# A decoder trunk step on one core: output projection in two passes over token halves, block keys as the stationary operand, and gate rows spread by a single-pass matmul

## The chip, the cores and the metric

The kernel runs on one core of one Trainium2 chip. The metric is the device time of one launch in microseconds (us). The engines of the core work side by side, each through its own queue of instructions: TensorE (PE) for matmuls and transposes, VectorE (DVE), ScalarE (ACT) and GpSimd (POOL) for element work, SyncE (SP) for issuing DMAs. They wait for each other by semaphores.

## The reference, cut to what matters

Two request groups share the weights: a prompt of 512 tokens and 8 decode requests of 4 tokens (32 rows). Together they make TT = 544 token columns. There are two layers, D = 1024.

```python
def trunk_layer(x, c, pos, conv_buf, attend, recur, lw):
    sh1, sc1, g1, sh2, sc2, g2 = adaln(c, wm, bm)
    xn = rmsnorm(x, n1) * (1 + sc1) + sh1
    ... = jnp.split(xn @ wi, points, axis=-1)          # input projection
    o_c, o_s, o_w, win_state = attend(q, kv_c, kv_s, kv_w)
    ...                                                # gated attention, mLSTM heads h
    x = x + g1 * (concat([a_out, h], -1) @ wo)         # output projection, residual
    xn = rmsnorm(x, n2) * (1 + sc2) + sh2
    x = x + g2 * conv_ffn(xn, ...)                     # silu(conv3(u)) * gate @ w_down

def nsa_cmp_sel(q, cm, sb, q_pos):                     # compressed-block branch
    s = jnp.einsum('btkgd,bnkd->btkgn', qg, cm[:, :, 0]) * scale   # 8 block means for a prompt

def mlstm_chunk(state, inp):
    m_t = jnp.maximum(a, d.max(axis=2))                # running maximum of the gates
    w = jnp.einsum('btnd,bsnd->btsn', q, k) * jnp.exp(d - m_t)
```

## The kernel before, in words

All activations lie transposed: feature on the partition (8 slices of 128, `KC`), token on the free axis (`xT`, `xnT`, 544 columns). A matmul that must be close to fp32 is made of three single-pass fp32r matmuls: the rounded operand (`hiX`, `hiO`, `hiU`), and the remainder (`xnT` and the weight slab after `low`): high by high, high by low, low by high. ACT makes the high part, DVE the low part. A PSUM bank holds 512 columns, so each output chunk of 128 features uses two banks, with 272 columns each (`HALF`), and each of the three matmuls is issued once for either half, with its weights loaded anew for each.

A layer runs through these stages, each written out by hand in the queue of every engine:

- **Input projection** (L828 and its neighbours): 11 weight slabs by 5 token tiles. Beside it DVE works out the gates. `gate_max` (DVE, after tile 1 of slab 2) scans the running maximum `Grow` (4 heads x 512 tokens) and signals `gt_max`; PE waits for that in `gate_columns` (L763) after tile 2 of slab 2.
- **mLSTM heads**, h = 0 to 3 (L883 to L919, with `mod_part`, L702, of the next adaLN in between). L883 spreads head h's row of `-Grow` over 128 partitions by a fp32 matmul of 4 rows (a one-hot stationary operand); DVE adds the causal mask to it, ACT takes the exponentials `E`, DVE multiplies by the scores (L888) to `W`, and PE multiplies `W` by the values (L916, L919). In head 0, `cmp_scores` (L860) computes the compressed-block scores: 16 fp32 matmuls with 128 queries stationary and the 16 columns of the block keys `KmBD` moving.
- **Attention** loop over 32 steps, then the decode branch.
- **Output projection** (L1236): 8 chunks of 128 output features; in each, for 8 slices k, three matmuls by two halves, 48 matmuls. After each chunk DVE adds the gated result to `xT` (`residual`), ACT squares it (`square`), and PE adds the squares over partitions one chunk later (`norm_sum`, L661). `history` (L1220) turns the convolution's history beside it.
- **Norm** (`spread` on PE L672, `inverse_root` on DVE L1795 and L1797, `root` on ACT L1427, `modulated` on DVE and ACT: L1803, L1436, L1810). It needs the squares of all 8 chunks, so it begins when the projection has ended.
- **First up product** (`up_first`, L1256): 96 matmuls with the first 128 columns of either half of `w_up`; it takes slice k as soon as its low part is there. Then ACT splits the next weight chunk (`split_w(1, 1)`, L1697), loads the table for SiLU, and copies the product out of PSUM (L1711 to L1713), which `up(1, 0)` (L1276) waits for, as it does for DVE's low part of that weight chunk (L1827).
- **ConvFFN**: five rounds of four chunks (L1276) and a down product (L1349), a half round, and the next layer's first norm.

## Time and profile before

| | us |
|---|---|
| median of 3 runs | 1777.68 (1774.59 to 1778.5) |
| the profiled execution | 1782.34 |
| its span from the first to the last instruction | 1780.3 |
| PE busy | 1687.9 (95%) |
| DVE busy | 914.8 (51%) |
| ACT busy | 609.1 (34%) |
| POOL busy | 176.0 (10%) |
| mean granted PE clock | 0.96 of full |

The profile is one execution. "Busy" is time in which at least one instruction of the engine was in work; "granted clock" is the share of PE's full 2.4 GHz that the chip let it have, and in a stretch it is one of two levels, 1.2 or 2.4 GHz, or a mean over both. The chain of work is followed back from the last instruction to what released each, so its stretches are those that set the time. A fp32 matmul appears in it as two records, an fp32r matmul as one.

### The profile page before, as it was taken

What the parts mean: (1) busy time and instruction counts of PE and PEld (TensorE: products, weight loads), DVE (VectorE), ACT (ScalarE), POOL (GpSimd) and SP (SyncE); (2) the same over time, 40 slices, a digit from 0 to 9 for tenths busy, and PEclk for the clock granted to TensorE, in tenths of its full rate; (3) what the DMA queues carried; (4) which work ended last, traced back from release to release, by engine and by line L of the source; (5) the groups of instructions that cost most, each with busy time, mean ns of one, the idle gap of its engine ahead of it and who ended that gap; (6) DMA issues with size and microseconds to landing.
All of it is one profiled execution on the core that took longest, in us unless ns stands there. A gap on an engine that the chain in (4) does not pass through costs nothing.

```text
span 1780.3 us, 37058 instructions
## 1 busy us (share of the span) xinstructions
PE 1687.9 (95%) x14727; PEld 1521.1 (85%) x14727; DVE 914.8 (51%) x2371; ACT 609.1 (34%) x1162; POOL 176.0 (10%) x284
## 2 busy tenths in 40 slices
PE   5899999998989999999989999899898999999998
PEld 3799976556989999999979998655698999999997
DVE  2534434657365645546463452475645654645544
ACT  2322135545142324224143222564333422413314
POOL 1011012432010000000001101144111000000001
PEclk9899988998989999999999998999898999999999
DMA  8436269458442222212123453742764221322201
GB/s 288 129 89 189 86 232 298 124 185 179 90 167 71 95 95 95 95 48 95 51 76 95 147 152 143 261 120 61 210 119 142 95 96 49 108 81 95 95 25 56
DMA packets 156397, 219.40 MB, mean 123 GB/s; under 512 B 11450, under 2 KB 116218, under 8 KB 155788
## 3 DMA queue, kind: packets, MB, share of 16 engines
q1 hardware_dynamic: 151344, 201.45, 36.0%
q0 software_dynamic: 4896, 15.71, 3.4%
q8 instruction: 116, 1.90, 0.5%
q14 instruction: 41, 0.34, 0.1%
HBM read 208.77 MB, written 16.68 MB: 127 GB/s over the span
## 4 chain that ended last, share of the span: by engine, by line
PE 90%; DVE 4%; ACT 2%; issue 1%; DMA 1%; DVEq 1%; POOL 1%; ACTq 0%; SPq 0%
PE ps L1276 29%; PE ps L1349 15%; PE ps L828 13%; PE ps L1236 6%; PE ps L702 3%; PE ps L945 2%; PE ps L960 2%; PE ps L873 2%; PE ps L916 1%; PE ps L1065 1%; PE ps L888 1%; PE ps L814 1%; PE ps L1256 1%; PE ps L823 1%; PE ps L822 1%
## 5 line engine op out<-in xcount | busy, mean ns | idle before, releaser
L1276 PE MATMUL ps<-work_r,big_r 128*128 128x272 f32 x1344 | 279.5, 289 | 1.4 <-ACT work L1713 0.4
L1276 PE MATMUL ps<-work_r,slab_r 128*128 128x272 f32 x1344 | 278.7, 288 | 0.0
L1276 PE MATMUL ps<-xnT_r,big_r 128*128 128x272 f32 x1344 | 276.7, 287 | 0.0
L1276 PEld LDWEIGHTS ps<-work_r,big_r 128*128 128x128 f32 x1344 | 210.4, 188 | 3.9 <-issue 3.9
L828 PE MATMUL ps<-slab_r,work_r 128*128 128x256 f32 (+1 forms) x976 | 213.4, 286 | 0.0
L1276 PEld LDWEIGHTS ps<-xnT_r,big_r 128*128 128x128 f32 x1344 | 211.8, 188 | 0.0
L1276 PEld LDWEIGHTS ps<-work_r,slab_r 128*128 128x128 f32 x1344 | 210.8, 188 | 0.0
L1827 DVE TENSOR_TENSOR slab_r<-slab,big_r 128x2048 fp32r<-128x2048 f32 (+1 forms) x84 | 170.2, 2036 | 48.2 <-ACT big_r L1697 44.1
L828 PEld LDWEIGHTS ps<-slab_r,work_r 128*128 128x128 f32 x976 | 163.4, 191 | 2.7 <-issue 2.5
L1716 ACT ACTIVATE big<-big,work 128x560 f32<-128x560 f32 x44 | 33.6, 765 | 372.3 <-DVE big L2452 372.3
L1349 PE MATMUL ps<-side_r,big_r 128*128 128x272 f32 x696 | 145.8, 291 | 0.9 <-DVE big_r L1827 0.9
L1349 PE MATMUL ps<-big_r 128*128 128x272 f32 x696 | 143.9, 288 | 0.0
L1349 PE MATMUL ps<-side_r,slab_r 128*128 128x272 f32 x696 | 143.2, 287 | 0.0
L2396 DVE TENSOR_TENSOR work<-ps,modT 128x32 f32<-128x32 f32 x112 | 21.5, 192 | 236.3 <-PE ps L1349 174.4
L1349 PEld LDWEIGHTS ps<-side_r,big_r 128*128 128x128 f32 x696 | 108.7, 189 | 2.6 <-DVE big_r L1827 1.3
L1349 PEld LDWEIGHTS ps<-big_r 128*128 128x128 f32 x696 | 109.5, 189 | 0.0
L1349 PEld LDWEIGHTS ps<-side_r,slab_r 128*128 128x128 f32 x696 | 109.1, 189 | 0.0
L1697 ACT ACTIVATE big_r<-slab 128x2048 fp32r<-128x2048 f32 x44 | 84.3, 1916 | 48.0 <-PE ps L1276 48.0
L828 PE MATMUL ps<-work_r 128*128 128x256 f32 (+1 forms) x336 | 96.5, 287 | 0.0
L828 PE MATMUL ps<-work_r,xnT_r 128*128 128x256 f32 (+1 forms) x336 | 94.2, 280 | 0.0
L828 PE MATMUL ps<-slab_r,xnT_r 128*128 128x256 f32 x320 | 90.8, 284 | 0.0
L2567 POOL DMA_DIRECT2D out<-work x32 | 18.2, 573 | 640.0 <-ACT work L1754 399.8
(466 smaller groups left out, 3189.6 us busy)
## 6 DMA issues: line engine op xcount, KB each, us to landing
slab<-in_w_mod SPq DMA_DIRECT2D x23, 2048.0 KB, 9.3
slab<-in_w_up SPq DMA_DIRECT2D x44, 1024.0 KB, 7.6
slab<-in_w_in SPq DMA_DIRECT2D x20, 1024.0 KB, 6.1
slab<-in_w_down SPq DMA_DIRECT2D x20, 1024.0 KB, 6.2
slab<-in_cache_cmp_kv SPq DMA_DIRECT2D x128, 128.0 KB, 2.0
slab<-in_cache_sel_kv SPq DMA_DIRECT2D x96, 128.0 KB, 2.0
big<-in_cache_win_kv SPq DMA_DIRECT2D x16, 512.0 KB, 8.0
out<-in_cache_win_kv POOLq DMA_DIRECT2D x16, 508.0 KB
```

Source lines behind the costliest of these rows:

```text
L702: ins = mm(bank[32 * q:32 * q + 32, 0:128], cT[:, k, :], wv[:, k, 128 * q:128 * q + 128], start=k == 0, stop=k == KC - 1, tile_position=(0 ...
L828: ins = mm(ps[n % 4][:, 0:cw], x, fr(wt[:, k, :]), start=k == 0 and m == 0, stop=k == KC - 1 and m == 2)
L873: mm(ps[2 * (s % 2) + k][:, 0:nk], proj[h_, t, 128 * g:128 * g + 128], proj[h_, 0:t + 1, c:c + 128], start=True, stop=True).then_inc(a_s.s ...
L945: ins = tr(ps[4 + k][:, 128 * i:128 * i + 128], Pq[u % 6][:, 128 * i:128 * i + 128], ident)
L960: ins = mm(ps[6][64 * k:64 * k + 64, 128 * i:SEQ], proj[:, i, c + 64 * k:c + 64 * k + 64], PT[:, n % 2, k, 512 * i:384 * i + SEQ], start=b ...
L1236: ins = mm(ps[2 * (c % 3) + b][:, 0:HALF], wt, fr(x[:, k, HALF * b:HALF * b + HALF]), start=k == 0 and n == 0, stop=k == KC - 1 and n == 2)
L1276: ins = mm(ps[2 * half + b][:, 0:HALF], wt, fr(x[:, k, HALF * b:HALF * b + HALF]), start=k == 0 and n == 0, stop=k == KC - 1 and n == 2)
L1349: ins = mm(ps[bank + b][:, 0:HALF], wt, fr(x[:, k, HALF * b:HALF * b + HALF]), start=k == 0 and n == 0, stop=k == n_k - 1 and n == 2)
L1697: A_(fr(hiU[:, q % 2, :, :, :]), src[:, :, :, cc:cc + 128], ACT.Copy).then_inc(w_hi.sem, 1)
L1716: A_(cv[:, s, 0:UPW - 2], cv[:, s, 0:UPW - 2], ACT.Silu, bias=cbias[:, s:s + 1]).then_inc(u_si.sem, 1)
L1827: return tt(fr(dst), dst, fr(hi).bitcast(F), ALU.subtract)
L2396: tt(tmp.rearrange("p (b t) -> p b t", b=NB), hi[:, SEQ - HALF:HALF].rearrange("p (b t) -> p b t", b=NB), bc(gs, 2, NT), ALU.mult)
```

## The change

- **Output projection in two passes.** All 8 chunks are computed for the token half `HALVES[0]` (columns 272 to 543, with the decode rows), then all 8 for `HALVES[1]` (columns 0 to 271). A chunk and half use one bank of five in turn. `residual`, `square`, `norm_sum`, `root`, `inverse_root`, `scaled`, high and low parts are done by halves. The norm of half 0 runs beside the second pass, `up_first` begins with half 0 right after it and has the sums and the spread of half 1 in its midst. The high and low parts of the projection's input are made by halves too, those of the second half beside the first pass. `history` moves from chunk 5 to chunk 4 of the second pass, and the signal that frees slab 0 for the next load from chunk 4 to chunk 4 of the second pass.
- **Block keys stationary.** `cmp_scores` becomes four fp32 matmuls with `KmBD` (32 columns) stationary, each in its own column group, and 512 queries moving; ACT copies the result (`csT`), and four fp32 matmuls turn it, with `csT` stationary and 64 columns of the identity moving. They stand after `scores_of(2)` of head 0.
- **Gate rows by fp32r.** `Grow` is split into a rounded part and a remainder in `Gparts` (rows 0 to 3 and 32 to 35), and L883 becomes one fp32r matmul of 36 rows. DVE gets two operations of 36 x 512 at the layer's start and, in `gate_max`, two copies and a subtraction of 4 x 512 ahead of `gt_max`.

The core of the diff (semaphore counts and the small helpers of the half norms on ACT and DVE are left out; they do for a half what `square`, `root`, `scaled` and so on do for the whole):

```diff
+        Gparts, spread_rows = side[64:100, 0:SEQ], side[64:100, SEQ:2 * SEQ]
...
+        KmBD = rstd[:, 432:464]
...
+        csT = PTc_now
+        cmp_columns = ident.rearrange("p (g x) -> p g x", g=AG)[:, :, 0:16]
...
+            def half_sum(m, k, h, frees=None):
+
+                pe.wait_ge(*act_at(m, "square", k, h))
+                for q in ((2, 3), (0, 1))[h]:
+                    ins = mm(ps[6][32 * q:32 * q + 32, 0:NG4], ones[:, 0:32], sq[:, k % 2, NG4 * q:NG4 * q + NG4], start=k == 0,
+                             stop=k == KC - 1, tile_position=(0, 32 * q), skip_group_check=True)
+                    if frees is not None and q == 0:
+                        ins.then_inc(slab_out[frees], 1)
+                ins.then_inc(n_pe.sem, 1)
...
+            def half_spread(m, h):
+
+                pe.wait_ge(*dve_at(m, "inverse", 0, h))
+                for q in ((2, 3), (0, 1))[h]:
+                    rows, c, n = K["quarter"][ROWS_OF[h], q:q + 1].to_broadcast([64, 128]), NG4 * q, min(NG4, SEQ - NG4 * q)
+                    ins = mm(ps[7][:, c:c + n], rows, r4[ROWS_OF[h], 0:n], start=True, stop=True)
+                if h == 0:
+                    ins = mm(ps[5][:, 448:448 + TS], rows, r4[ROWS_OF[h], n:NG4], start=True, stop=True)
+                ins.then_inc(n_pe.sem, 1)
...
+                    for g in range(AG):
+                        ins = mm(ps[7][32 * g:32 * g + 32, :], KmBD[:, :], proj[:, :, 128 * g:128 * g + 128], start=True,
+                                 stop=True, tile_position=(0, 32 * g), skip_group_check=True)
+                    ins.then_inc(cm_raw.sem, 1)
+
+                def cmp_scores_turned():
+
+                    pe.wait_ge(cm_rawc.sem, cm_rawc.at(1, L))
                     for t in range(PT_):
-                        for g in range(AG):
-                            ins = mm(ps[7][:, 64 * t + 16 * g:64 * t + 16 * g + 16], proj[:, t, 128 * g:128 * g + 128],
-                                     KmBD[:, :], start=True, stop=True)
+                        ins = mm(ps[7][:, 64 * t:64 * t + 64], csT[:, 128 * t:128 * t + 128], cmp_columns, start=True, stop=True)
                     ins.then_inc(cm_s.sem, 1)
...
-                    mm(ps[0][:, :], view("onehot", "p (h n) -> p h n", h=MH)[0:MH, h, :], Grow, start=True, stop=True).then_inc(ml_g.sem, 1)
+                    mm(ps[0][:, :], fr(spread_rows[:, 128 * h:128 * h + 128]), fr(Gparts), start=True, stop=True).then_inc(ml_g.sem, 1)
...
+                    if h == 0:
+                        cmp_scores_turned()
...
+                mid = 2 * L + 1
+                for h in range(2):
+                    for c in range(8):
+                        i, n_ = c // 4, 8 * h + c
+                        if h == 0:
+                            pe.wait_ge(d_lo.sem, d_lo.at(c + 1, L))
+                        if n_ >= OUT_BANKS:
+                            pe.wait_ge(o_add.sem, o_add.at(n_ - OUT_BANKS + 1, L))
+                        if n_ == 8:
+                            pe.wait_ge(x_lo.sem, x_lo.at(X_OUT + 2 * KC, L))
+                        cc = 128 * (c % 4)
+                        lo = slab[i][:, :].rearrange("p (k n) -> p k n", k=8)
+                        for k in range(KC):
+                            if n_ == 0:
+                                pe.wait_ge(x_lo.sem, x_lo.at(X_OUT + k + 1, L))
+                            wh, wl = fr(hiO[i][:, k, cc:cc + 128]), fr(lo[:, k, cc:cc + 128])
+                            for n, (wt, x) in enumerate(((wh, hiX), (wh, xnT), (wl, hiX))):
+                                ins = mm(ps[n_ % OUT_BANKS][:, 0:HALF], wt, fr(x[:, k, HALVES[h]]), start=k == 0 and n == 0,
+                                         stop=k == KC - 1 and n == 2)
+                                if n_ == 12 and k == 0 and n == 0:
                                     ins.then_inc(slab_out[0], 1)
-                    ins.then_inc(o_acc.sem, 1)
-                    if c:
-                        norm_sum(2 * L + 1, c - 1, frees=1 if c == 7 else None)
-                    if c == 5:
-                        history()
-                norm_sum(2 * L + 1, KC - 1)
-                spread(2 * L + 1)
+                        ins.then_inc(o_acc.sem, 1)
+                        if h == 0:
+                            for k in ((), (), (0,), (1, 2), (3,), (4,), (5,), (6,))[c]:
+                                half_sum(mid, k, 0)
+                        elif c == 0:
+                            half_sum(mid, KC - 1, 0)
+                        else:
+                            half_sum(mid, c - 1, 1, frees=1 if c == 7 else None)
+                        if n_ == 9:
+                            half_spread(mid, 0)
+                        if n_ == 12:
+                            pe.wait_ge(*act_at(mid, "rd", 0, 0))
+                            history()
...
+                    for h in range(2):
+                        b = 1 - h
+                        if h == 0:
+                            pe.wait_ge(o_add.sem, o_add.at(14, L))
+                            pe.wait_ge(x_lo.sem, x_lo.at(X_N2_DEC, L))
+                        for k in range(KC):
+                            if h:
+                                pe.wait_ge(x_lo.sem, x_lo.at(x_n2(k, 1), L))
+                            for half in range(2):
+                                wh, wl = fr(hiU[:, 0, k, half, :]), fr(lo[:, k, half, 0:128])
+                                for n, (wt, x) in enumerate(((wh, hiX), (wh, xnT), (wl, hiX))):
+                                    ins = mm(ps[2 * half + b][:, 0:HALF], wt, fr(x[:, k, HALVES[h]]),
+                                             start=k == 0 and n == 0, stop=k == KC - 1 and n == 2)
+                                if h and k == KC - 1:
+                                    ins.then_inc((u_acc, g_acc)[half].sem, 1)
+                            if h == 0 and k == 2:
+                                half_sum(mid, KC - 1, 1)
+                            if h == 0 and k == 5:
+                                half_spread(mid, 1)
...
+                        act.wait_ge(cm_raw.sem, cm_raw.at(1, L))
+                        A_(csT, ps[7][:, :], ACT.Copy).then_inc(cm_rawc.sem, 1)
...
+                def input_high(k, h):
+
+                    A_(fr(hiX[:, k, HALVES[h]]), xnT[:, k, HALVES[h]], ACT.Copy).then_inc(x_hi.sem, 1)
+
                 for k in range(KC):
-                    A_(fr(hiX[:, k, :]), xnT[:, k, :], ACT.Copy).then_inc(x_hi.sem, 1)
-                split_out(1)
+                    input_high(k, 0)
...
+                mid = 2 * L + 1
                 for c in range(8):
                     act.wait_ge(o_add.sem, o_add.at(c + 1, L))
-                    square(2 * L + 1, c)
+                    half_square(mid, c, 0)
+                    if c == 0:
+                        split_out(1)
+                    for k in ((), (), (0, 1), (2, 3), (4, 5), (6, 7), (), ())[c]:
+                        input_high(k, 1)
+                for c in range(8):
+                    act.wait_ge(o_add.sem, o_add.at(8 + c + 1, L))
+                    half_square(mid, c, 1)
+                    if c == 0:
+                        half_root(mid, 0)
+                    if c == 1:
+                        half_rd(mid)
+                    for k in ((), (0, 1), (2, 3, 4), (5, 6, 7), (), (), (), ())[c]:
+                        half_high(mid, k, 0, 24)
                     if c == 4:
+                        act.wait_ge(n_pool.sem, in_norm(n_pool, mid, 1))
+                        A_(fr(hiX[:, :, SEQ:TT]), xnT[:, :, SEQ:TT], ACT.Copy).then_inc(x_hi.sem, 1)
+                    if c == 5:
                         act.wait_ge(slab_in[2], slab_loads("ffn", 2, L))
                         split_w(0, 0, False)
-                root(2 * L + 1)
+                half_root(mid, 1)
+                for k in range(KC):
+                    half_high(mid, k, 1, 24)
...
+                ts_(fr(Gparts), K["onehot"][64:100, :], 0.0, None, ALU.mult)
+                cp(fr(spread_rows), K["onehot"][64:100, :])
...
+                    cp(fr(zero4), Grow)
+                    drain()
+                    cp(fr(Gparts[0:MH, :]), fr(zero4).bitcast(F))
+                    tt(fr(Gparts[32:32 + MH, :]), Grow, fr(zero4).bitcast(F), ALU.subtract)
...
+                for c in range(8):
+                    dve.wait_ge(o_acc.sem, o_acc.at(8 + c + 1, L))
+                    residual_half(c, ps[(8 + c) % OUT_BANKS], 16 + c, 1).then_inc(o_add.sem, 1)
+                    if c == 0:
+                        half_var(mid, 0)
+                        half_inverse(mid, 0)
+                    for k in ((), (0, 1, 2), (3, 4, 5), (6, 7), (), (), (), ())[c]:
+                        half_scaled(mid, k, 0)
+                    for k in ((), (0, 1), (2, 3, 4), (5, 6, 7), (), (), (), ())[c]:
+                        half_low(k, 0)
+                    if c == 4:
+                        dve.wait_ge(x_hi.sem, x_hi.at(X_N2_DEC, L))
+                        low(xnT[:, :, SEQ:TT], hiX[:, :, SEQ:TT]).then_inc(x_lo.sem, 1)
                     if c == 5:
                         split_w(0, 0)
                     if c == 6:
                         dve.wait_ge(cv_t.sem, cv_t.at(1, L))
-                        cp(convS[:, :, :].rearrange("p c n -> p (c n)"), ps[7][:, 0:16 * FC])
+                        cp(convS[:, :, :].rearrange("p c n -> p (c n)"), ps[5][:, 0:16 * FC])
                         dve.wait_ge(states_kept, 2 * L + 1)
                         V.memset(up[:, :, 0:2], 0.0)
-                inverse_root(2 * L + 1)
+                half_var(mid, 1)
+                half_inverse(mid, 1)
+                for k in range(KC + 1):
+                    if k < KC:
+                        half_scaled(mid, k, 1)
+                    if k:
+                        half_low(k - 1, 1)
```

## Rows read from the trace of the kernel before

**Rows 1.** The page's part 4, the chain that ended last, by engine

```profile
PE 90%; DVE 4%; ACT 2%; issue 1%; DMA 1%; DVEq 1%; POOL 1%; ACTq 0%; SPq 0%
```

**Rows 2.** The chain, layer 0, output projection to ConvFFN: start us, us, what

```profile
437.73 13.81 PE ps L1236 x96
...
451.90 6.23 PE ps L1236 x48
...
486.34 6.25 PE ps L1236 x48
...
494.59 0.48 PE ps L661 x8
...
496.84 2.12 PE ps L672 x8
...
516.84 3.25 PE ps L1276 x24
```

**Rows 3.** Stretches: length, busy time of five engines, PE clock, DMA share, GB/s

```profile
294.00:296.00 2.00, 1.67 (x6) 0.87 (x6) 0.29 (x1) 1.97 (x4) 1.78 (x4) 0.59 1.06 140
...
496.00:500.00 4.00, 2.42 (x10) 2.29 (x10) 1.48 (x3) 0.20 (x1) 0.00 (x0) 0.50 1.00 412
```

**Rows 4.** Timeline, layer 0: start us, us, instruction [idle before]

```profile
294.33 0.92 PE L945 MATMUL ps<-shape_constants,xnT 128*128 128x128 f32 x2 [2.22 <-POOL xnT L2604]
...
445.65 0.49 DVE L2398 SCALAR_TENSOR_TENSOR xT<-ps,modT,xT 128x272 f32<-128x272 f32 x1
446.06 0.46 DVE L2399 SCALAR_TENSOR_TENSOR xT<-ps,modT,xT 128x240 f32<-128x240 f32 x1
...
501.73 0.57 PE L1256 MATMUL ps<-work_r,big_r 128*128 128x272 f32 x1 [2.47 <-DVE xnT_r L1810]
...
509.33 0.72 ACT L1436 ACTIVATE work_r<-xnT,modT 128x512 fp32r<-128x512 f32 x1 [0.59 <-DVE xnT L1803]
509.96 1.90 ACT L1697 ACTIVATE big_r<-slab 128x2048 fp32r<-128x2048 f32 x1
511.88 1.28 ACT L1711 ACT_TABLE_LOAD   x1
511.89 2.29 DVE L1827 TENSOR_TENSOR slab_r<-slab,big_r 128x2048 fp32r<-128x2048 f32 x1 [1.05 <-ACT big_r L1697]
```

**Rows 5.** The chain, layer 1, mLSTM head 0

```profile
1090.16 1.05 PE ps L883 x2
1091.21 1.92 PE ps L888 x6
1093.13 6.93 PE ps L860 x32
...
1101.73 4.67 PE ps L916 x20
```

**Rows 6.** The chain, layer 0, head 0 and head 1

```profile
230.59 3.71 PE ps L888 x6
...
242.91 4.24 PE ps L916 x20
...
256.74 2.50 PE ps L916 x20
```

**Rows 7.** Timeline: small matmuls, and ACT's last exponential of layer 1, head 0

```profile
389.90 1.06 PE L1075 MATMUL ps<-work 128*32 128x512 f32 x8
390.90 0.71 PE L1179 MATMUL ps<-decode_v_means,work 128*128 128x128 f32 x4
...
1094.14 0.40 ACT L1555 ACTIVATE work<-work,RT 128x128 f32<-128x128 f32 x1
```

**Rows 8.** Chain of PE and timeline of DVE around `gate_max`, layer 0

```profile
95.11 5.82 PE ps L828 x48
...
100.47 0.21 DVE L1921 TENSOR_SCALAR last_max_diagonal<-shape_constants,work 4x4 f32<-4x4 f32 x1
```

**Rows 9.** Loads of the adaLN weights (2 MB each), issue to landing

```profile
DMA to landing us min/median/max: 7.9/9.4/25.5
```

142 lines of the change are left out of this document (90 added, 52 removed).

## The prediction, made before the changed kernel was run

> **What bounds the kernel now.** I read the page first: the chain that ended last is PE for 90% of the span, DVE for 4%, ACT for 2% [rows 1]. So a cut on PE counts in full wherever PE is never waiting, and elsewhere only what waits counts. Then I read the chain by stages, the timeline of all engines in the stages that the diff touches, and the granted clock there.
>
> Layer 0's output projection begins at 437.73 and its last chunk ends at 486.34 + 6.25 = 492.6; ConvFFN proper begins at 516.84 [rows 2], 79.1 us in all. From 492.6 PE has only the last sum (494.59) and the spread (496.84) until `up_first` starts at 501.73 [rows 4]. The reader is to see that the wait has two prices. One is the time itself, 9.1 us less some 2.6 of PE work. The other is the clock: in 496 to 500 it is 0.50 [rows 3], the level of 1.2 GHz, so the spread takes 2.12 and the first up matmuls run at half pace. The second layer does the same (79.9 us).
>
> In the heads, PE is the chain as well. `cmp_scores` takes 6.93 of it [rows 5], and the product behind it, L916, takes 4.67 and 4.24, against 2.50 in head 1 [rows 5, 6]: 20 records at half and at full clock.
>
> All sums are made against the profiled execution (1782.34; span 1780.3), which lies 4.7 above the median of the runs; I take the difference off at the end.
>
> **The projection in two passes.** Nothing is added to the number of the large matmuls: before, the weights were loaded anew for either half too, so two passes are the same 384 matmuls a layer, and 48 cost 6.23 [rows 2]. The 54.9 up to the last chunk's end grows by: seven more boundaries between runs of large matmuls (13 for 6), each with a sum of two matmuls for four and a restart of the stream. A boundary with its sum now costs 451.90 - 437.73 - 13.81 = 0.36 [rows 2]; with half the sum and 0.2 for the restart, an estimate, I take 0.5 each, 3.5. One double sum is 0.15. The spread of half 0 is half of 2.12 at twice the clock, 0.5, and its extra columns 0.1. So the 16th half chunk ends after 59.1.
>
> Does DVE or ACT hold up the passes? A half chunk with boundary is 3.1 + 0.4 = 3.5. A residual half is 0.49 [rows 4] plus, in the first pass, two 32-column operations and a drain, about 0.9; a weight quarter's low part beside it is 1.2 (half of the 2.29 for twice its size [rows 4]), of inputs 0.4 each. The heaviest first-pass slot is c = 1, 0.9 + 2 x 1.2 = 3.3. A half operation of the norm takes 0.41, which is how long after L2398's start the next one starts [rows 4], so the heaviest slot of the second pass is 0.5 + 6 x 0.4 = 2.9. Both hide, with 0.2 to 0.6 to spare; if the cover is gone each slot costs its excess, and there are sixteen. POOL's decode part gets its input in the second pass's second chunk and is wanted three chunks (10 us) later; its three operations take some 3, and its eight cache DMAs move forward behind them, beside the slab load that is now freed 13 us later but still wanted after 516. Both queues have room.
>
> Then the tail, from the end of the 16th half chunk. PE: sum 0.37, 18 up matmuls 2.3, the last sum 0.35, done at 3.1. DVE, ACT, DVE (variance 0.3, root 0.3, reciprocal 1.0 with the hops) end at 4.9; PE gets there at 5.5, spreads until 6.3. DVE scales slice 0 (6.8), ACT makes its high part (0.5), DVE the low part: 7.8, just when PE has done half 0 (8.0). From there DVE needs 2 x 0.41 = 0.82 a slice and PE 0.75, so DVE leads: last low part at 13.5, PE done at 14.4. What is late next is what stood behind the norm on ACT: the last high part ends at 13.2, `split_w(1, 1)` takes 1.90 and ends at 15.1, the table load 1.28, the copies out of PSUM 0.9, 17.3; DVE's low part of that weight chunk, 2.29, ends at 17.4 [rows 4]. `up(1, 0)` waits for both. Before, this chain was over 2 us before PE came. So PE stands for 3.0.
>
> 59.1 + 17.4 = 76.5, and the first matmul starts 0.6 earlier since the first high and low parts are halves: 3.2 gained per layer, of which the clock can take some back. A rest of PE of that size has a precedent: L945 at 294.33 has 2.22 of idle time before it [rows 4], and the clock of 294 to 296 is 0.59 [rows 3]. If it falls after 3.0 idle, some 3.5 us run at half pace, 1.8 lost. I put that at one half: 0.9. **2.3 per layer, 4.6 in all.** Bounds: nothing (every hidden slot late by 0.2) to 5 a layer (boundaries 0.3, no fall).
>
> "TensorE: Matmul & The Clock Gate" in the Trainium skill, Part 1, says that the half-rate clock is the default and that idleness brings it back; by that rule alone the fall at the gap is sure, 1.8 and not 0.9 a layer. "ScalarE: Activation LUTs" in the Trainium skill, What ACT_TABLE_LOAD costs, adds a drain of 1.38 us to each switch, 2.66 in all; here the load follows 0.02 after the split [rows 4] and shows 1.28. By the page the tail would be 0.9 to 1.3 longer a layer; I go by the row.
>
> **Block keys stationary.** From L888 to L916 head 0 takes 1101.73 - 1091.21 = 10.5 in layer 1 and 12.3 in layer 0 [rows 5, 6]. After: L888 1.92, then four matmuls of 32 columns by 512, whose nearest row is L1075's four (8 records, 1.06 in all [rows 7]: they run side by side), the second L888 0.64, then the wait for `csT`. ACT's last exponential ends 3.3 after L888's start (1094.14 + 0.40) [rows 7], the copy of 512 columns is 0.7 (as L1436's 0.72 [rows 4]), so it is there at 4.0 to 4.1. The turn is four matmuls with 128 x 128 weights; L1179 has two in 0.71 [rows 7], L860 sixteen in 6.93 at half clock [rows 5], 0.22 at full: 0.9 to 1.4, I take 1.0. L916 starts at 5.05: **5.5 saved in layer 1**. L916 itself can fall from 4.67 to 2.50, since the 7 us of 16-column matmuls are gone; I count 1.7 of 2.2. In layer 0 the clock is down already in L888 (3.71 for 1.92 [rows 5, 6]). All at half clock L916 starts after 3.7 + 2.0 + 1.2 + 1.7 = 8.6, all at full after 5.0; nearer the first, 4.2 saved, and 0.9 of L916's 1.7. Sum 12.3.
>
> **Gate rows.** A fp32 L883 of 512 columns is 1.05 [rows 5]; one fp32r matmul goes by 5.82 / 48 = 0.121 for 256 columns [rows 8], so 0.25: 0.8 in each of four heads, since DVE's mask, ACT and PE's own next product all hang on its end. 2 x 4 x 0.8 = 6.4. It is paid for in the input projection: `gt_max` comes at about 100.75 (100.47 + 0.21, a drain) and PE asks for it at 95.11 + 5.82 = 100.93 [rows 8], 0.2 later. Two copies and a subtraction of 512 columns go in between. One-source operations of that width lie near 0.45, the two-source one at 0.65, so 1.5: PE, with its queue of large matmuls behind, stands for 1.35. **2.7 lost.** The two operations at the layer's start lie where DVE is 4 us ahead: nothing.
>
> **Sum:** 4.6 + 12.3 + 6.4 - 2.7 = 20.6. 1782.3 - 20.6 = 1761.7 profiled, 1777.7 - 20.6 = **1757** for the median.
>
> **The rivals.** (A) The projection gains nothing: DVE is late in the slots and in the tail. For: 0.2 to spare in one slot, a serial tail. Against: the slots average under 2.5 of 3.5. 1762. (B) Head 0 stays at half clock in both layers. For: layer 0 is there already. Layer 1 then starts L916 after 8.7 and saves 1.8 + 0; layer 0 3.7 + 0: 5.5 for 12.3, 1764. (C) The clock holds everywhere: no fall at the gap (+1.8), layer 0 at full from L888 on (+3.1, and 0.8 in L916), layer 1 the last 0.5: 1751. (D) The other side: the boundaries, one every 3.5 us, bring the clock to half in the second pass and `up_first`. A large matmul is then some 0.23 (an estimate, nearly twice the 6.23 / 48 = 0.13 [rows 2]); for 192 + 48 matmuls that is 24 a layer, 1805. It decides from 105 slow matmuls a layer on. Against: 6 boundaries a layer, with 0.36 each, leave it at full. (E) The adaLN weights bind the shorter heads: they land 7.9 to 9.4 after issue [rows 9], and are wanted 11.2 after it for 11.9 now; only with a landing over 11.2 does it eat the gate rows' 6.4 and part of the rest, 1770 to 1775.
>
> **How the numbers follow.** Forecast 50%, A 14%, B 12%, C 17%, D 3%, E 4%. The range reaches from below C to above B: 1746 to 1768; outside are D, E and the tails. A measurement of this kernel tells 0.2% (3.6 us) from no change. Faster 0.94, same 0.03 (E at its worst), slower 0.03 (D).
>
> **What would show it.** Half chunks near 3.5 apart without waits; `up_first` directly behind the last; a rest of PE near 3 before L1276's successor and ACT's weight split in it; L916 of head 0 near 2.5 in layer 1; L883's successor at 0.25; a new wait of 1.3 in `gate_columns` for DVE. Wrong would be waits for residuals or low parts between half chunks, a clock under 1 in the passes, or a turn that waits for ACT over 1 us.

## The result and the profile after

The kernel after runs in 1765.31 us (median of 4 runs, 1762.24 to 1767.06), the kernel before beside it in 1776.35 (4 runs, 1774.59 to 1778.5). The ratio is 0.9935, 95% interval 0.9916 to 0.9955: 11 us faster, where the forecast was 20.6. The profiled execution took 1767.06, its span is 1765.2 against 1780.3, so the two traces differ by 15.1 us, and the ledger below is of these 15.1.

The chain that ended last, by engine, in the kernel after:

```profile
PE 88%; DVE 5%; DMA 2%; ACT 2%; issue 1%; DVEq 1%; POOL 1%; SPq 0%; ACTq 0%
```

Against [rows 1] PE's share is down by two points and DMA's up by one. That one point is new: it is the adaLN weights. The chain of the kernel after, in order of time (start us, us, what), first layer 0, then layer 1:

```profile
234.08 1.64 PE ps L925 x8
235.72 3.39 PE ps L982 x20
...
242.45 0.42 PE ps L947
...
247.88 2.50 PE ps L982 x20
...
253.97 1.50 PE ps L952 x6
...
258.75 2.50 PE ps L982 x20
...
266.87 11.24 DMA slab<-in_w_mod
278.16 1.95 PE ps L760 x64
...
426.54 11.87 PE ps L1306 x72
...
500.25 1.91 ACT big_r L1802
...
502.18 2.30 DVE slab_r L1967
...
504.53 43.79 PE ps L1354 x336
...
1088.43 1.10 PE ps L925 x8
1089.53 2.29 PE ps L982 x20
...
1119.57 12.49 DMA slab<-in_w_mod
1132.10 3.62 PE ps L760 x64
...
1279.45 10.52 PE ps L1306 x72
...
1290.33 3.16 PE ps L1306 x24
```

The line numbers have moved: L916 is L982 now, L883 is L947, L888 is L952, L702 (the adaLN products) is L760, L763 (the gate columns) is L821, L1236 is L1306, L1276 is L1354, and the block keys' turn is L925. Read head 0 first. Against [rows 5] L860's 6.93 has become a turn of 1.10 (1.64 in layer 0), since the four products with the keys stationary (1.07) run beside ScalarE's work and are not in the chain. L982 takes 2.29 there, against 4.67. Then read the two L982 of layer 0: heads are 10.87 apart (258.75 - 247.88), where before they were 11.92. Then the DMA rows. Such a row runs from the issue to the landing; TensorE waited only for its last part. What it waited for, over the whole execution (us in total, times, longest):

```profile
PE ps L1354 <- DVE slab_r L1967: 5.0, 2, 2.5
...
PE ps L760 <- DMA slab<-in_w_mod: 3.9, 2, 2.6
...
PE ps L821 <- DVEq L2068: 2.7, 2, 1.4
```

None of the three has a counterpart before. The first is the rest ahead of the second up chunk, which the forecast put at 3.0; the second is the wait for the weights, the third the one at the gate columns. Single transfers of the adaLN weights in layer 0's heads, each with its issue (first and last start, us) and its time to landing, answer to [rows 9]:

```profile
L573 SPq DMA_DIRECT2D slab<-in_w_mod x1: 368/368/368, 244.9 to 244.9; - x1
...
DMA to landing us min/median/max: 8.5/8.5/8.5
...
L573 SPq DMA_DIRECT2D slab<-in_w_mod x1: 368/368/368, 266.9 to 266.9; - x1
...
DMA to landing us min/median/max: 11.2/11.2/11.2
```

Five loads follow one another there, issued at 244.9, 251.7, 255.8, 262.6 and 266.9, and they take 8.5, 8.8, 10.2, 10.3 and 11.2: each longer than the one before. The last is wanted at 276.9, 10.0 after its issue, and lands at 278.1. In layer 1 the five take 9.0, 7.8, 10.4, 11.3 and 12.5.

Last the clock, in stretches (length, busy time of PE, PEld, DVE, ACT, POOL, then PE clock, DMA share, GB/s):

```profile
255.00:280.00 25.00, 22.66 (x403) 18.04 (x401) 11.43 (x46) 12.82 (x53) 3.09 (x5) 1.00 1.03 373
265.00:270.00 5.00, 4.49 (x74) 2.99 (x73) 2.78 (x9) 2.63 (x8) 0.00 (x0) 1.00 1.01 364
504.50:508.00 3.50, 3.47 (x17) 3.47 (x18) 2.57 (x10) 1.59 (x2) 0.00 (x0) 0.57 0.03 5
945.00:950.00 5.00, 5.00 (x43) 4.67 (x43) 2.67 (x3) 0.82 (x2) 0.00 (x0) 1.00 0.78 239
955.00:960.00 5.00, 5.00 (x32) 4.95 (x32) 0.85 (x7) 0.00 (x0) 0.00 (x0) 0.69 0.00 0
1115.00:1120.00 5.00, 5.00 (x93) 3.63 (x97) 2.92 (x13) 3.54 (x15) 0.00 (x0) 1.00 1.02 374
1130.00:1135.00 5.00, 2.90 (x56) 2.87 (x60) 0.42 (x4) 2.36 (x12) 0.00 (x0) 0.72 0.32 90
1140.00:1145.00 5.00, 4.84 (x20) 2.95 (x19) 2.19 (x12) 3.01 (x13) 2.66 (x5) 0.50 0.38 112
```

The reader is to see three falls. At 504.5 the second up chunk begins behind a rest of 2.5 us and the clock is 0.57, as in [rows 3]. At 955 it is 0.69 with TensorE busy all the time: this stands behind the new wait at `gate_columns` (1.4 us, at 952). And from 1130 to 1135 it is 0.72: this stands behind the wait of 2.6 us for the weights, and L760 takes 3.62 there for its 1.95. The 0.50 of 1140 to 1145 begins at 1139, behind one more rest (2.1 us); the kernel before has a rest and a fall at that place too (2.2 us, at 1152). In 255 to 280, 265 to 270 and 1115 to 1120 the DMA share is 1.03, 1.01 and 1.02: the transfers run without a gap.

How far the kernel after is ahead of the one before (us), at the same instruction of each, from the two traces:

| place | layer 0 | layer 1 |
|---|---|---|
| input projection starts | 1.0 | 10.3 |
| gate columns | -0.1 | 8.2 |
| head 0 starts | -0.1 | 6.7 |
| head 0, L982 starts | 7.4 | 12.4 |
| last product of head 3 | 12.3 | 17.4 |
| first product with values | 12.8 | 12.7 |
| output projection starts | 11.2 | 13.2 |
| second up chunk starts | 12.3 | 16.4 |
| last stage of ConvFFN starts | 11.0 | 14.9 |

The heads give 12.4 and 10.7, more than forecast (18.7 for both). Ahead of them 1.0 and 3.6 are lost, behind them 4.7 in layer 1, and 1.6 in layer 0's attention. The projection gives 1.1 and 3.2 and loses 1.3 and 1.5 of it in the first round behind it.

### The profile page after: what moved, and what is told of

The parts are those of the page before. It is cut to its first block, busy times and chain, and to the rows that moved or that the text cites. A ratio compares the mean times of both kernels' runs of the same rounds, so it can differ in the third digit from the quotient of the medians.

```text
span 1765.2 us, 37108 instructions
## 1 busy us (share of the span) xinstructions
PE 1674.0 (95%) x14687; PEld 1505.8 (85%) x14687; DVE 929.0 (53%) x2433; ACT 618.4 (35%) x1214; POOL 175.5 (10%) x284
## 4 chain that ended last, share of the span: by engine, by line
PE 88%; DVE 5%; DMA 2%; ACT 2%; issue 1%; DVEq 1%; POOL 1%; SPq 0%; ACTq 0%
PE ps L1354 29%; PE ps L1427 15%; PE ps L886 13%; PE ps L1306 6%; PE ps L760 2%; PE ps L1011 2%; PE ps L1026 2%; PE ps L937 2%; DMA slab<-in_w_mod 1%; PE ps L872 1%; PE ps L1131 1%; PE ps L881 1%; PE ps L880 1%; DMA work<-in_x_sample 1%; PE ps L982 1%
## 5 line engine op out<-in xcount | busy, mean ns | idle before, releaser
L1354 PE MATMUL ps<-work_r,big_r 128*128 128x272 f32 x1344 | 280.5, 290 | 6.1 <-DVE slab_r L1967 5.0
L1354 PE MATMUL ps<-work_r,slab_r 128*128 128x272 f32 x1344 | 279.7, 289 | 0.0
L1354 PE MATMUL ps<-xnT_r,big_r 128*128 128x272 f32 x1344 | 277.4, 288 | 0.0
L1354 PEld LDWEIGHTS ps<-work_r,big_r 128*128 128x128 f32 x1344 | 211.5, 189 | 8.7 <-DVE slab_r L1967 5.5
L1354 PEld LDWEIGHTS ps<-xnT_r,big_r 128*128 128x128 f32 x1344 | 212.7, 188 | 0.0
L1354 PEld LDWEIGHTS ps<-work_r,slab_r 128*128 128x128 f32 x1344 | 211.7, 189 | 0.0
## 6 DMA issues: line engine op xcount, KB each, us to landing
slab<-in_w_mod SPq DMA_DIRECT2D x23, 2048.0 KB, 11.3
```

What stands on the lines that cost most here:

```text
L1354: ins = mm(ps[2 * half + b][:, 0:HALF], wt, fr(x[:, k, HALF * b:HALF * b + HALF]), start=k == 0 and n == 0, stop=k == KC - 1 and n == 2)
```

## Where the half clock lies

One reading puts these together. I took the windows of the whole span from 60 us on in stretches of 4 us and, for each with a clock under 0.97, its busy time of TensorE times one minus the clock. The sum is the time that half clock costs in that execution, roughly. The last column takes it off the span and moves the start of the input projection to 57.3 us for all.

| kernel | median us | ratio to before | span of the trace | half clock | rest of the span |
|---|---|---|---|---|---|
| before | 1776.35 | 1 | 1780.3 | 54.7 | 1725.6 |
| after | 1765.31 | 0.9935 | 1765.2 | 40.8 | 1725.3 |
| heads alone | 1768.28 | 0.9941 | 1757.6 | 33.5 | 1726.2 |
| projection alone | 1778.03 | 1.0001 | 1776.6 | 48.7 | 1729.2 |
| keys alone | 1768.92 | 0.9972 | 1776.6 | 52.9 | 1724.9 |
| gate rows alone | 1772.24 | 0.9981 | 1764.9 | 41.6 | 1725.0 |
| early signal | 1753.58 | 0.9878 | 1746.2 | 24.2 | 1725.4 |
| early loads | 1753.49 | 0.9881 | 1751.1 | 30.1 | 1722.8 |
| both | 1750.39 | 0.9868 | 1752.3 | 34.2 | 1718.9 |
| all three edits | 1747.05 | 0.9834 | 1744.4 | 30.6 | 1714.7 |
| half the bytes | 1753.92 | 0.9896 | 1750.8 | 30.2 | 1722.8 |
| heads fixed | 1753.92 | 0.9876 | 1755.4 | 41.4 | 1718.3 |
| rest filled | 1749.39 | 0.9846 | 1745.6 | 27.6 | 1720.0 |
| fillers | 1745.41 | 0.9838 | 1746.7 | 29.9 | 1718.3 |

The kernels behind the second row are those of the experiments below.

Of the 15.1 us between the traces of before and after, 13.9 are half clock that is gone. By this account, what the change saves in matmuls is about given back by what it adds in waits (2.7 at the gates, 3.9 for the weights) and in the passes' boundaries. The last column is rough: the early signal takes away 2.7 us of waiting, and its entry is that of the kernel after. The spans also show how far one execution can stray. The keys alone have runs from 1762.44 to 1785.61, and their traced one (1778.39) is 9.5 above their median; the traced one of the heads alone (1759.5) is 8.8 below its median, that of the early signal (1748.02) 5.6 below. So a difference of some us between two traces is no verdict; the ratios are.

## The experiments

The ratios below are all to the kernel before, run on the same chip in the same rounds.

**The two parts alone.** The hunks of the change, sorted: keys and gate rows on the kernel before, and the projection, its norm and the first up products on the kernel before.

```
heads alone:      KmBD, csT, cmp_scores, cmp_scores_turned, Gparts, spread_rows, gate_max
projection alone: two passes, half_sum ... half_low, up_first, SPLIT_NORMS
```

> The kernel before with the block keys stationary and the gate maxima through the fp32r split, and the output projection, the norm and the first up products left as they were. The forecast's terms: 12.3 us for the keys, 6.4 for the gate rows, 2.7 lost at the gate columns, so 16.0 us faster than before (ratio 0.991). Ledger of the two traces (kernel after): head 0 gains 8 us in either layer, heads 1 to 3 3 to 4, the gate wait costs 1.4 a layer and another 1.6 of clock in layer 1, the wait for the modulation weights and the slow matmuls behind it take about 5 back in layer 1, so 12.8 on the profiled executions, of which the timed runs show 11.0 for 15.1, so about 9.5 us faster (ratio 0.9945). If the modulation weights were no limit, the gap between the last head and the first turned probabilities would be as before. Both waits (1.4 us at the gate columns, over 1 us for the modulation weights) should be seen in this trace too.

> The kernel before with the output projection in two passes, the norm by halves and the first up products by halves, and the heads left as they were. The forecast: 2.3 us a layer, 4.6 in all (ratio 0.9974). The ledger of the two traces: 1.1 and 3.2 us gained up to the second chunk of the up projection, 1.4 and 1.5 given back in the first rounds of the feed-forward part by slow matmuls behind the 2.5 us rest, so 1 to 2 us in all (ratio 0.999 to 0.9995). That it gains nothing (rival A) would give 1.000.

Heads alone: 1768.28, ratio 0.9941 (0.9920 to 0.9962), 10.5 us. Projection alone: 1778.03, ratio 1.0001 (0.9982 to 1.0021), nothing. So all that the timed change gives comes from the heads, and the 4.6 us of the forecast for the projection are outside the interval (0.9974). The trace of the projection alone is 1.9 ahead between the start of the projection and the second up chunk in layer 0, and 2.4 in layer 1, and no clock falls at its gap; but between the heads' start and their end in layer 1 it loses 3.3, where it has no changed instruction: the clock is down from 1088 on (0.53), sooner than before, and again in 1112 to 1116 (0.57), where before stood at 1.00. In the heads alone both new waits are there, 2.7 us at the gate columns and 1.5 for the weights, and no clock falls behind the gate columns in either layer.

**Keys alone and gate rows alone.**

```
keys alone:      heads alone, with the old fp32 product of Grow and without the split
gate rows alone: heads alone, with KmBD as the moving operand as before
```

> The kernel before with the block keys stationary alone. Forecast: 12.3 us (ratio 0.9931). Both layers' head 0 gains 8 us in the kernel after with the gate rows' 0.8 in it: so 7 a layer, 14 us, of which half clock is 2 us or more a layer; the gate wait isn't there; the modulation weights are wanted once in 11.9 us for two, more than 10.9, so no wait for them. 0.992 to 0.993. If half clock returns elsewhere, 0.995.

> The kernel before with the gate rows through the fp32r split alone: 8 products of 1.05 us become 8 of 0.25 to 0.44, forecast 6.4 us less 2.7 for the gate wait, so 3.7 (ratio 0.998). By the rows of after (0.43 apart, 0.6 saved each) 5.0 less 2.7 less 1.6 for the half clock behind the wait in layer 1: 0.7 us (0.9996).

Keys alone: 1768.92, ratio 0.9972 (0.9944 to 0.9999), 5.0 us where 12 to 14 were expected. Gate rows alone: 1772.24, ratio 0.9981 (0.9958 to 1.0004), 3.4 us; that is close to the forecast's 3.7, but the interval reaches no change. The trace of the keys alone shows where some of the rest went, in layer 0: head 0 gains 3.8, and heads 1 to 3 give 3.5 of it back, with no instruction changed in them. Its stretches there:

```profile
244.00:248.00 4.00, 4.00 (x69) 2.42 (x59) 3.02 (x10) 0.62 (x3) 0.00 (x0) 1.00 0.01 5
248.00:252.00 4.00, 4.00 (x65) 3.39 (x67) 1.47 (x3) 2.02 (x7) 0.00 (x0) 0.60 0.42 121
260.00:264.00 4.00, 4.00 (x40) 2.83 (x43) 2.35 (x7) 2.66 (x8) 0.00 (x0) 0.80 1.05 403
264.00:268.00 4.00, 3.49 (x50) 2.70 (x41) 1.21 (x4) 0.28 (x1) 0.00 (x0) 0.77 1.04 384
276.00:280.00 4.00, 4.00 (x67) 3.33 (x66) 1.25 (x3) 1.42 (x5) 0.00 (x0) 0.57 1.05 391
```

At 248, 260, 264 and 276 the clock is between 0.57 and 0.80; in the kernel before it fell in heads 1 to 3 only once, at 276. In this layer the half clock of head 0 is not removed by removing the 16-column matmuls, it has in part moved into the heads behind. It is one execution, and in its layer 1 head 0 gains 4.3 and heads 1 to 3 another 1.0. With the gate rows as well, in the traces of the kernel after and of the heads alone, heads 1 to 3 of both layers are at 1.00.

**The wait at the gate columns.** VectorE gives the signal for the maxima before it splits them:

```diff
-                    cp(fr(zero4), Grow)
-                    drain()
-                    cp(fr(Gparts[0:MH, :]), fr(zero4).bitcast(F))
-                    tt(fr(Gparts[32:32 + MH, :]), Grow, fr(zero4).bitcast(F), ALU.subtract)
                     dve.drain().then_inc(gt_max.sem, 1)
+                    cp(fr(zero4), Grow)
+                    drain()
+                    cp(fr(Gparts[0:MH, :]), fr(zero4).bitcast(F))
+                    tt(fr(Gparts[32:32 + MH, :]), Grow, fr(zero4).bitcast(F), ALU.subtract)
```

> The kernel after with the signal for the gate maxima given before VectorE splits them, in place of behind the split; the heads are covered by the later signal of the gate exponents. If the split is what TensorE waits for at the gate columns, the wait of 1.4 us a layer is gone, and with it the half clock that follows it in layer 1 (950 to 960 us): 1.4 + 3.0 = 4.4 us faster than after (ratio to before 0.991). If the wait only gives time back that another wait takes later (block means, modulation weights), up to 1.4 of it in each layer returns in the heads' stage: then 2 us or less. If the wait was there for the scan itself, nothing changes (0.9935).

1753.58, ratio 0.9878 (0.9846 to 0.9910): 10 us under the kernel after, where 4.4 was the most expected. The wait is gone, and so is the fall behind it. The same place in layer 1 (the gate columns are at 943.5):

```profile
941.00:946.00 5.00, 5.00 (x47) 4.85 (x46) 3.63 (x10) 0.38 (x1) 0.00 (x0) 1.00 0.00 0
946.00:951.00 5.00, 5.00 (x45) 4.92 (x44) 1.51 (x10) 1.80 (x4) 2.12 (x5) 1.00 0.10 17
951.00:956.00 5.00, 5.00 (x45) 5.00 (x44) 2.72 (x2) 2.83 (x6) 2.43 (x5) 1.00 0.62 196
```

TensorE is busy for 5.00 of each 5.00 us at clock 1.00, where the kernel after had 0.69 in 955 to 960. Is the fall caused by the wait? Five traces have this wait of 1.35 us in both layers (after, heads alone, gate rows alone, early loads, half the bytes), and the clock fell within 1 us behind 4 of the 10, once of these in layer 0 (gate rows alone). In the nine traces without the wait it fell at none of the 18 places. So the wait brings the fall, but not each time, and 1.6 us is its price where it comes.

The other 6 us are less half clock elsewhere; that the edit causes them was not shown. The loads are as they were, and TensorE still waits for the weights, 1.1 us in either layer, with no fall behind it.

**The loads of the adaLN weights.** Each load waits for the products that read its slab, no longer for the turn of their sums:

```diff
                     else:
-                        sp.wait_ge(mod_t.sem, mod_t.at(g - 2))
+                        sp.wait_ge(mod_acc.sem, mod_acc.at(g - 2))
                     load_mod(g)
```

and, as a control, the kernel after with half the columns in each load (`512 * c:512 * c + 256`, read twice by the products).

> The kernel after with each load of modulation weights of the heads' stage released when the products that read its slab are done, in place of when their sums have been turned two operations later: the same bytes and the same matmuls. If the wait for the last modulation weights comes from their late issue, it goes (1.3 us in layer 0, 2.6 in layer 1) and with it the half clock at 1132 to 1147 us (some 3 us): 4 to 6 us faster than after (ratio to before 0.990 to 0.991). If the DMA queues' rate is the limit (eight transfers of 2 MB in a row at 385 GB/s, 5.4 us each, for a period of 10.9 us per two), issuing earlier fills only the gaps at 243 to 255 us and takes away 1 to 3 us. If those waits cost nothing because the next stage waits for ScalarE anyway, nothing changes (0.9935).

> The kernel after with each load of modulation weights cut to half its columns, 1 MB in place of 2; the same matmuls read the first half twice (this leaves out half of the modulation weights). If the transfer rate together with the late issue makes TensorE wait, the wait goes, and the time is that of the early loads: 1753 to 1755 us (ratio 0.988), with no DMA wait in the trace. If the loads are no limit, 0.9935 as after. If it is more than 3 us faster than the early loads, the transfers also cost something by contention.

Early loads: 1753.49, ratio 0.9881 (0.9848 to 0.9914), 9.6 us under the kernel after by the ratios. Half the bytes: 1753.92, ratio 0.9896 (0.9873 to 0.9919), 6.9 us under it. The two agree, and in neither does TensorE wait for the weights. With half the bytes the five loads take 5.1 to 6.6. With the full bytes they still take 9.6 to 11.2, but are issued at 241.3, 245.6, 252.4, 256.5 and 263.3, that is, set against the products, by turns 2.4 and 4.9 us sooner; in layer 1 they even take 10.8 to 12.4, and nothing waits. So the rate leaves no slack, and lateness makes the wait; either remedy is enough. The size of the wait differs from trace to trace, though: the four traces with late loads and heads 10.9 apart have 0.7 (gate rows alone), 1.5 (heads alone), 2.2 (early signal) and 3.9 us (after). The 9.6 and 6.9 are more than any of these waits. In layer 1 the kernel after is 4.7 behind its own heads at the first product with values; with the early loads it is 0.6 ahead (22.2 and 22.8 against before). What is late next is ScalarE, in the chain of that version:

```profile
1121.93 1.88 PE ps L760 x64
...
1128.10 1.28 ACT L1707
...
1129.63 1.28 ACT L1687
...
1132.68 1.09 PE ps L1011 x4
```

The last adaLN product runs beside this chain, from 1124.6 and without a wait; ScalarE's two table loads are at 1128.10 and 1129.63, and the turned probabilities of this chain (L1011) come at 1132.68. This is what the kernel before waited for at that place as well.

**Both, and the projection again.** Both edits on the kernel after, and both on the heads alone with the projection in one pass:

```
both:        kernel after + early signal + early loads
heads fixed: heads alone  + early signal + early loads
```

> The kernel after with the early signal for the gate maxima and the early loads of modulation weights, without the edit of the second up chunk. Its difference to the version with the same heads and the projection in one pass (0.9876) is what the two passes and the first up products are worth there; its difference to the version with all three edits (0.9834) is what the second up chunk's earlier high part is worth. If two passes are worth the forecast's 4.6 us as soon as the heads are mended: 1749 us, 0.985, and the edit of the up chunk 2 to 3 us. If two passes are worth nothing, as measured alone: 1754, 0.9876, and the edit carries all 7 us. By the traces (waits of 2.5 us that become 1.1, two times) the edit should carry 2.8.

> The kernel before with keys, gate rows, the early signal and the early loads, and the output projection in one pass as it was. If the projection in two passes is worth nothing (1.000 measured alone), this is as fast as the version with all three edits but for that version's 2 us from the second up chunk: ratio 0.984 to 0.986. If two passes are worth the 4.6 us of the forecast once the heads no longer hide it, this one is 4 to 5 us slower than the other.

Both: 1750.39, ratio 0.9868 (0.9848 to 0.9888). Heads fixed: 1753.92, ratio 0.9876 (0.9848 to 0.9904). The two passes are worth 1.4 us there, less than the intervals can tell from nothing. In the traces the last column of the table agrees: 1718.9 and 1718.3. The edits together are hardly more than either alone. If they added, the ratio would be 0.9824, outside the interval, so they do not add. What each wins is mostly half clock, which would explain it; that is not shown.

**The rest ahead of the second up chunk.** ScalarE's high part of that chunk moves from behind the last input high part to where ScalarE waits for the reciprocal:

```diff
                 half_root(mid, 1)
+                act.wait_ge(*pe_at(mid, "sum", KC - 1, 1))
+                split_w(1, 1, False)
                 for k in range(KC):
                     half_high(mid, k, 1, 24)
...
-                split_w(1, 1, False)
                 with act.Fori(0, NG) as j:
```

> The kernel after with three edits: the signal for the gate maxima before the split, the loads of modulation weights released by the products that read the slab, and ScalarE's high part of the second up chunk directly behind the root of the second norm half, in its rest of 3 us there, in place of behind the last high part of the inputs. Edits one and two gave 11 to 12 us each against after, and the traces show that what a run wins is nearly all half clock that it no longer has (span times one minus the clock). If the two edits take away different episodes of half clock (232 to 240 and 950 to 960; 1132 to 1150), they add up in part: 1744 to 1748 us (ratio 0.982 to 0.984); if both only shift the kernel out of the same episodes, 1751 to 1754 (0.987). The third edit: the rest of 2.5 us ahead of the second chunk falls to about 1.3, 1 us a layer.

All three edits: 1747.05, ratio 0.9834 (0.9807 to 0.9861), the lowest ratio of the study; 18 us under the kernel after. Against the version with two edits it is 0.0034 or 6 us, with intervals that overlap, where the shortened waits give 2.8. The chain at its tail in layer 0:

```profile
494.98 0.53 ACT work_r L1521
...
496.01 2.24 DVE slab_r L1968
...
498.30 3.78 PE ps L1354 x28
```

ScalarE's split is out of the chain. VectorE's low part follows its last input low part after 0.4 us, and TensorE waits 2.2 us in the two layers, no longer 5.0. No clock falls behind it.

Against that stands the same rest, filled with work and not shortened, on the version with two edits:

```diff
+                    pe.wait_ge(o_add.sem, o_add.at(15, L))
+                    for _ in range(3):
+                        mm(ps[4][:, 0:448], ident, K["onehot"][:, 0:448], start=True, stop=True)
```

> The version with the early signal and the early loads, and between the first up products and the second chunk, where TensorE rests 2.5 us, three added products of 128x128 by 448 fp32 columns on a free bank (some 2.3 us at full clock; they compute nothing that is used). The second chunk starts when it did, or 0.3 us later. If the rest is what brings the half clock of the first matmuls behind it (1.1 us in layer 0 and 1.7 in layer 1 in the version without them), the first matmuls of the second chunk run at 1.00 and the time is 1 to 3 us below that version's 0.9868. If the half clock comes from elsewhere, the stretch behind stays under 1, and the time is the same. Against the version whose rest was cut to 1.1 us (0.9834), this one should stay 2.2 us or more slower, if that edit's worth was the rest and not the clock; if the clock was its worth, it is as fast.

1749.39, ratio 0.9846 (0.9819 to 0.9873). First the version with the rest left empty, around its end in layer 0:

```profile
500.00:502.00 2.00, 0.05 (x1) 0.06 (x1) 2.00 (x4) 1.97 (x5) 0.00 (x0) 0.88 0.00 0
502.00:504.00 2.00, 2.00 (x9) 2.00 (x10) 1.68 (x9) 0.93 (x1) 0.00 (x0) 0.50 0.03 8
504.00:506.00 2.00, 2.00 (x14) 2.00 (x14) 1.17 (x3) 1.17 (x2) 0.00 (x0) 0.76 0.02 4
```

and then with the three added products, where the second chunk starts at 498.1 (in 494 to 498 they fill the rest):

```profile
494.00:498.00 4.00, 3.89 (x19) 2.42 (x18) 2.70 (x2) 3.95 (x6) 0.00 (x0) 1.00 0.00 0
498.00:500.00 2.00, 1.85 (x14) 1.86 (x15) 1.76 (x10) 1.13 (x1) 0.00 (x0) 1.00 0.03 8
500.00:502.00 2.00, 2.00 (x18) 2.00 (x17) 1.09 (x4) 0.97 (x2) 0.00 (x0) 1.00 0.00 0
502.00:504.00 2.00, 2.00 (x18) 2.00 (x17) 1.05 (x4) 2.00 (x2) 0.00 (x0) 1.00 0.02 4
```

With 0.05 us of work in 500 to 502 the clock is 0.50 behind it; with the products it is 1.00 throughout, in both layers, and the first round of ConvFFN gives back nothing (under 0.1 us in either layer) against 1.4 and 1.6. That fits a fall that follows the rest, but two gaps prove little: in the six traces that have the rest of 2.5 us whole (after, projection alone, early signal, early loads, half the bytes, both), the clock fell behind 5 of 12 such gaps. With the rest cut or filled (this kernel, all three edits, fillers below) it fell behind none of 6. The ratio moved by 0.0022, 3.9 us, inside the intervals; from the version whose rest was cut it differs by 0.0012, so whether the edit's worth was the rest or the clock is not decided.

**Fillers ahead of the output projection.** On the version with all three edits:

```diff
                 state_sums(1)
+                fill(1)
                 rows_out(0)
...
                 pe.drain().then_inc(stage_done, 1)
+                fill(2)
                 pe.wait_ge(stage_done, stage_end(12, L))
```

> The version with all three edits, and three added products of 128x128 by 512 fp32 columns a layer on a free bank: one in TensorE's rest of 0.85 us ahead of the decode rows, two in its rest of 1.5 us ahead of the output projection. They compute nothing that is used. In the traces of all kernels the clock is at half from there into the projection's first chunk, some 5 us of TensorE time a layer. If short rests bring the clock down, the fillers keep it up and give 3 to 8 us (1739 to 1744). If it is the thin products there (32 rows by 64 columns of weights) that bring it down, nothing is gained, or 1 to 2 us are lost.

1745.41, ratio 0.9838 (0.9820 to 0.9857): no different from 0.9834. Its stretches:

```profile
412.00:416.00 4.00, 3.11 (x44) 2.44 (x44) 3.49 (x14) 1.68 (x2) 0.35 (x1) 0.93 1.05 322
416.00:420.00 4.00, 3.89 (x36) 2.87 (x32) 2.24 (x5) 2.23 (x2) 1.09 (x2) 0.50 1.06 214
420.00:424.00 4.00, 4.00 (x6) 1.94 (x7) 3.39 (x10) 2.85 (x9) 3.51 (x6) 0.50 1.61 296
```

In 420 to 424 TensorE is busy all 4.00 us, with the added products among them, and the clock is 0.50 still; it fell already at 415, ahead of them. A busy TensorE is thus not enough, and these three products in these places do not help. What would hold the clock there stays open.

## Why the prediction came out as it did

The range held the time and the direction was right; the size was 11.0 for 20.6. Part of that is luck: the time lies 2.7 under the end of the range, and the mechanism that took gain away in the traces, late adaLN weights, was the rival that the range left out, at 1770 to 1775. By the timed parts the missing 9.6 are, roughly, the projection's 4.6 (it gives nothing) and 5.5 of the heads' 16.0 (they give 10.5).

**The projection in two passes (4.6 forecast).** The steps were right: from the first matmul to the end of the 16th half chunk 59.5 in layer 1 (forecast 59.1), half chunks of 3.16 to 3.29, most boundaries 0.35 to 0.59 (1.2 and 1.8 where the spread and `history` stand in them), no wait between them, the tail to the second up chunk 17.2 (17.4), with ScalarE's weight split and VectorE's low part last in it, as the text had it, and a rest of 2.5 for 3.0. Two sizes were off. In layer 0 the first three half chunks run at half clock longer, 11.87 for 10.52, so 60.8. And the fall behind the gap, put at one half of 1.8, came in both layers of this trace, 1.3 and 1.5. Net it shows 1.5, and the part alone measures nothing: rival A by its time, though not by its mechanism, since VectorE was late in no slot. Over all traces the fall came behind 5 of 12 gaps, so the half was a fair value, and the size of one fall too. "TensorE: Matmul & The Clock Gate" in the Trainium skill, Part 1, says that idleness brings the half rate back; it does not say that every rest does, and the forecast's alternative, "sure" at this gap, read more into it. In the traces the fall stayed away in 7 of 12.

**The table load.** The forecast went by the row, 1.28 without a drain, and not by "ScalarE: Activation LUTs", What ACT_TABLE_LOAD costs, in the Trainium skill (2.66 with the drain). After, the split ends at 502.15, the load starts at 502.17 and takes 1.28, and the copy behind it starts at 503.46, with no room for a drain on either side: the row again.

**Block keys (12.3).** In the traces the heads' stage gained more than forecast: from the start of head 0 to L982 5.9 in layer 1 (forecast 5.3) and 6.4 in layer 0 (8.9), since the clock no longer falls in layer 0 until the turn. So rival B did not come. But alone the keys gave 5.0 in the timed runs, the term that was missed by most. In their trace a part of the half clock moved on into the heads behind, 3.5 us in layer 0; how much of the missing 7.3 that is in the median is open. The forecast priced the clock at the place where it fell, and counted it as gone when the place was gone.

**Gate rows (6.4) and their price (2.7).** The product is 0.43 and not 0.25, but the heads came 1.05 closer and not 0.8: the first scores product behind it also takes 1.50 there, where [rows 5] has 1.92. So the saving was undersized and its working wrong in detail. The wait at the gate columns is 1.35 a layer, as forecast. That the clock can fall behind it, in layer 1 of this trace for another 1.5 to 1.6, was missed.

**The adaLN weights: a step that failed.** Rival E had 4 in 100, on the ground that the weights land 7.9 to 9.4 after issue and are wanted 11.2 after it. The landing time was taken as a constant of the transfer. It is not: a load is 2 MB, 5.6 us at the 373 GB/s of 255 to 280, where the DMA share is 1.03, and two are due in each head, 11.2 us. That fits into a head of 11.9. Shorter heads, 10.9 apart, leave no slack; the transfers queue behind one another, the landings grow from 8.5 to 11.2 within a layer (in layer 1 to 12.5), and TensorE waits 1.3 and 2.6 us. In layer 1 the clock then falls, and 4.7 of the gain is lost by the first product with values; in layer 0 the wait had no fall behind it and nothing is lost (12.3, then 12.8). Experiments two ways, early issue and half the bytes, take the wait away and give 9.6 and 6.9 us in the timed ratios. The forecast's own rule (the rival decides only with a landing over 11.2) was the right test with wrong numbers in it: the landings grew to 11.2 and 12.5, and the weights were wanted 10.0 after their issue.

What stays open is how the 10 to 12 us of either single edit divide. The waits themselves are 2.7 and 3.9, the falls right behind them 1.6 and about 3 in this trace; the remainder is half clock at other places, which moves from trace to trace, and the two edits together gave hardly more than one. No experiment here isolates that.

## What to carry to other kernels

Before shortening a stage, divide the bytes that must arrive in it by the rate that the trace shows: a landing time read in a stage with slack no longer holds once the slack is gone. Signal what a consumer needs before computing what only a later one needs, and free a buffer when its last reader is done, not when the result of that reader has moved on: two moved lines were worth as much as the whole change. And price a wait on the engine that bounds the kernel by the slow matmuls behind it too.

## What the runs showed of the hardware

- The half clock made up 54.7 us of the traced kernel before, 52.9 of the keys alone and 24 to 49 of the others. It is the larger part of the difference to the kernel before in every trace but that of the keys alone (1.8 of 3.7). Between faster versions it need not be: 3.6 of 7.9 us from two edits to all three.
- It falls behind rests of TensorE, but not each time: behind 4 of 10 rests of 1.35 us (gate columns) and at none of the 18 places where that rest is missing; behind 5 of 12 rests of 2.5 us, and behind none of 6 that were cut to 1.1 us or filled.
- It also falls while TensorE is busy by the trace (keys alone, 4.00 of 4.00 us in 244 to 248 at 1.00 and in 248 to 252 at 0.60), and it stays down so: 4.00 of 4.00 us at 0.50 ahead of the output projection, with three dense products added in that stage.
- One core drew 364 to 403 GB/s in the stretches of the heads' stage shown here with a DMA share of 1.01 to 1.05. "Perfetto Trace Analysis" in the Trainium skill, Engine Utilization, gives 358 GB/s as a core's share and says that a core alone can go beyond it, up to some 435; these runs agree.
